# One modulation chunk for each k tile, and the order of the first loads, in a fused mLSTM and expert layer

## The diff under test

Each modulation chunk now holds shift and scale of one k tile for all eight input tiles (256 columns for each), so one product, one row copy of 256 columns and one turn of two blocks serve one k tile. Chunk U0 is laid out by k tile, loaded in parts into a buffer of its own outside the ring, and split into high and low parts piece by piece (512, 512 and 1,024 columns). The first constants' load carries columns 640 to 1,000 of 1,440 and the others come in two pieces behind the last modulation chunk. ScalarE writes the high parts of h directly from x * rstd (in place in xT), VectorE forms h itself with the same gain and bias and subtracts. TensorE runs the products with the high part of a k tile, a turn, the products with the low part, and a modulation product, in this order. Waits for the late constants (`d_late`) stand later in the kernel. Of the lines that the diff takes out, those of ScalarE, VectorE and TensorE are left out here: they stand in the kernel above.

```diff
+U0_PART = (slice(0, 512), slice(512, 1024), slice(1024, CH))
...
-            sp.dma_start(small[:, :], small_d).then_inc(d_const, 16)
+            sp.dma_start(small[:, C_ONE:S_WR], small_d[:, C_ONE:S_WR]).then_inc(d_const, 16)
             for k in range(0, KT, 2):
                 sp.dma_start(xT[:, k:k + 2, :], x_d[:, k:k + 2, :]).then_inc(d_tile[k // 2], 16)
-            sp.dma_start(wgr[:, :, :], wg_d).then_inc(d_wg, 16)
...
-            for c in range(N_DENSE):
+            for c in range(AT_M1, N_DENSE):
                 s = raw_slot(c)
                 sp.wait_ge(raw_free[s], raw_use(c) + 1)
                 if c == AT_A + 2:
                     sp.wait_ge(blk_ready, E_GL[1] + 1)
                 sp.dma_start(raw[s][:, :], wst_d[c, :, :]).then_inc(raw_full[s], 16)
+                if c == AT_M1:
+                    sp.dma_start(wgr[:, :, :], wg_d).then_inc(d_wg, 16)
+                    sp.dma_start(u0r[:, U0_PART[0]], wst_d[AT_U0, :, U0_PART[0]]).then_inc(d_wg, 16)
+                if c == AT_M1 + 2:
+                    rest = slice(U0_PART[1].start, CH)
+                    sp.dma_start(u0r[:, rest], wst_d[AT_U0, :, rest]).then_inc(d_u0, 16)
+                if c == AT_M1 + N_MOD1 - 1:
+                    for part in (slice(0, C_ONE), slice(S_WR, S_END)):
+                        sp.dma_start(small[:, part], small_d[:, part]).then_inc(d_late, 16)
...
+            act.preload_act_table_set(LN_EXP)
+            act.wait_ge(d_wg, 32)
             act.activation(wgh[:, :, :], wgr[:, :, :], ACT.Copy).then_inc(s_gw, 1)
...
+            def u0_hi(p):
+                if p:
+                    act.wait_ge(d_u0, 16)
+                act.activation(QH[0][:, U0_PART[p]], u0r[:, U0_PART[p]], ACT.Copy).then_inc(hi_ready, 1)
+            def mod_row(k):
+                chunk_used(act, AT_M1 + k)
+                if k >= 4:
+                    act.wait_ge(s_modT, k - 3)
+                act.activation(mrow1[:, k % 4, :], ps[:, 4, 0:2 * P], ACT.Copy).then_inc(s_mrow, 1)
+            def input_hi(k):
+                act.wait_ge(s_gain, k + 1)
+                for c, a, b in ((0, 0, TC), (1, TC, T)):
+                    act.activation(hhi[:, k, a:b], xT[:, k, a:b], ACT.Identity,
+                                   bias=mod[:, k, c:c + 1], scale=gain[:, k, c:c + 1]).then_inc(s_hhi, 1)
+            u0_hi(0)
             act.wait_ge(s_norm, 1)
             inv_rms(halves(rstd[:, :]), ps[:, 0:2, 0:HALF], D, s_norm)
...
+            input_hi(0)
+            mod_row(2)
+            input_hi(1)
+            u0_hi(1)
+            u0_hi(2)
+            input_hi(2)
+            for k in range(3, KT):
+                mod_row(k)
+                input_hi(k)
             split_hi(AT_U1, QH[1])
...
+            def u0_lo(p):
+                dve.wait_ge(hi_ready, p + 1)
+                part = U0_PART[p]
+                dve.tensor_tensor(QL[0][:, part], u0r[:, part], f32(QH[0][:, part]), ALU.subtract)\
+                   .then_inc(s_gw, 1)
+            def mod_row(k):
+                chunk_used(dve, AT_M1 + k)
+                dve.tensor_copy(mrow1[:, k % 4, :], ps[:, 4, 0:2 * P]).then_inc(s_mrow, 1)
             def normalise(k):
...
+                st.on(dve.tensor_tensor(xT[:, k, :], xT[:, k, :], rstd[:, :], ALU.mult))
+            def gains(k):
+                dve.wait_ge(s_modT, k + 1)
+                bias = col[:, B_MOD:B_MOD + 16].rearrange("p (s k) -> p s k", s=2)[:, :, k:k + 1]
+                st.do(dve.tensor_tensor(
+                    mod[:, 0:16, :].rearrange("p (s k) c -> p s k c", s=2)[:, :, k, :],
+                    ps[:, 5, 0:4].rearrange("p (s c) -> p s c", c=2), by(bias, [P, 2, 2]), ALU.add))
+                dve.scalar_tensor_tensor(gain[:, k, :], mod[:, 8 + k, :], 1.0,
+                                         by(col[:, G_1 + k:G_1 + k + 1], [P, 2]), ALU.add, ALU.mult)\
+                   .then_inc(s_gain, 1)
+            def modulated(k):
+                dve.wait_ge(s_gain, k + 1)
+                for c, a, b in ((0, 0, TC), (1, TC, T)):
+                    st.on(dve.tensor_scalar(hn[:, k, a:b], xT[:, k, a:b], gain[:, k, c:c + 1],
+                                            mod[:, k, c:c + 1], ALU.mult, ALU.add))
             def input_lo(k):
...
+                dve.wait_ge(s_hhi, 2 * k + 2)
+                st.wait()
                 dve.tensor_tensor(hlo[:, k, :], hn[:, k, :], f32(hhi[:, k, :]), ALU.subtract)\
                    .then_inc(s_hlo, 1)
+            u0_lo(0)
+            mod_row(0)
             dve.wait_ge(s_norm, 2)
...
+            normalise(0)
+            gains(0)
+            modulated(0)
+            mod_row(1)
+            normalise(1)
+            input_lo(0)
+            for k in range(1, KT):
+                gains(k)
+                modulated(k)
+                if k == 2:
+                    u0_lo(1)
+                if k < KT - 1:
+                    normalise(k + 1)
+                input_lo(k)
+                if k == 2:
+                    u0_lo(2)
             split_lo(AT_U1, QH[1], QL[1])
...
+            def mod_product(k):
+                if k:
+                    pe.wait_ge(s_mrow, k)
+                slot = raw_slot(AT_M1 + k)
+                pe.wait_ge(raw_full[slot], (raw_use(AT_M1 + k) + 1) * 16)
+                for kk in range(KT):
+                    g = kk % 4
                     last = nc.tensor.matmul(
...
+                        ps[32 * g:32 * g + 32, 4, 0:2 * P], csil[:, kk, :],
+                        raw[slot][:, kk * 2 * P:(kk + 1) * 2 * P], start=kk < 4, stop=kk >= 4,
+                        tile_position=(0, 32 * g))
                 last.then_inc(raw_free[slot], 1)
             def mod2_product(i):
...
+            def mod_turned(k):
+                if k:
+                    pe.wait_ge(s_gain, k)
+                pe.wait_ge(s_mrow, k + 1)
+                for b in range(2):
+                    last = mm(ps[:, 5, 2 * b:2 * b + 2], mrow1[:, k % 4, b * P:(b + 1) * P],
                               cst[:, C_CMB:C_CMB + 2], True, True)
                 last.then_inc(s_modT, 1)
                 last.then_inc(done, 1)
...
+            def outer_groups(k):
+                yield ([(ps[0:GP, 6 + a, 0:HALF], cut_half(a)) for a in range(2)],
+                       wgh[:, k, :], wgl[:, k, :], s_gate)
+                for b in range(2):
+                    o = (2 * k + b) * P
+                    yield ([(ps[:, 2 * b + a, 0:HALF], cut_half(a)) for a in range(2)],
+                           QH[0][:, o:o + P], QL[0][:, o:o + P], u_ready)
+            def outer_hi(k):
+                pe.wait_ge(s_hhi, 2 * k + 2)
+                if k in (0, 2, 4):
+                    pe.wait_ge(s_gw, 3 + k // 2)
+                for groups, hi, lo, _ in outer_groups(k):
+                    for out, part in groups:
+                        mm(out, hi, part(hhi[:, k, :]), k == 0, False)
+                    for out, part in groups:
+                        mm(out, lo, part(hhi[:, k, :]), False, False)
+            def outer_lo(k):
                 pe.wait_ge(s_hlo, k + 1)
...
+                for groups, hi, _, done in outer_groups(k):
+                    for out, part in groups:
+                        last = mm(out, hi, part(hlo[:, k, :]), False, k == KT - 1)
                     if k == KT - 1:
...
+                        last.then_inc(done, 1)
             pe.wait_ge(d_const, 16)
             square_sums(hn, s_sum1, s_norm)
             pe.wait_ge(s_csil, 3)
...
+            mod_product(0)
             mod_turned(0)
...
+            mod_product(1)
+            mod_turned(1)
+            mod_product(2)
             pe.wait_ge(s_norm, 2)
...
+            for k in range(KT):
+                outer_hi(k)
+                if k + 2 < KT:
+                    mod_turned(k + 2)
+                outer_lo(k)
+                if k + 3 < KT:
+                    mod_product(k + 3)
             pe.sem_inc(blk_ready, E_GL[0])
             chunk_split(AT_U1)
...
+            pe.wait_ge(s_gain, KT)
+            pe.wait_ge(s_mrow, KT)
...
-    wm1 = wm[:, 0:2 * D].reshape(2, 4, P, 2, 4, 2, P).transpose(4, 0, 2, 1, 3, 5, 6).reshape(8, P, CH)
+    wm1 = wm[:, 0:2 * D].reshape(KT, P, 2, KT, P).transpose(3, 1, 0, 2, 4).reshape(N_MOD1, P, CH)
...
+    wu0 = wu[:1].reshape(1, P, 2, KT, P).transpose(0, 1, 3, 2, 4).reshape(1, P, CH)
+    wst = np.concatenate([wu0, wm1, wu[1:], wl[N_O:N_O + N_GE], wq[:N_Q, 0], keys, wv[1:],
```

More of the change, by code:

```diff
@@ L67 @@
 N_DENSE = AT_OUT + N_OUT
-C_ID, C_ONE, C_FWD, C_BWD, C_STRICT, C_IOTA, C_NEGF, C_NEGB = (P * i for i in range(8))
-C_MF = 8 * P
+C_ID, C_STRICT, C_IOTA, C_NEGF, C_NEGB, C_ONE = (P * i for i in range(6))
+C_MF = 6 * P
 C_MB = C_MF + 1
@@ L83 @@
 B_IN, B_MOD, G_1, G_2, G_F, G_N, P_S, W_END = 0, 52, 100, 108, 116, 124, 132, 136
-S_COL = 1088
+S_COL = 832
 S_C = S_COL + W_END
@@ L124, in v_at @@
     return AT_V + i if i else k_at(N_K)
+EARLY = len(U0_PART) + 1
 def split_no(c):
     if c > AT_V:
-        return N_U + N_K + 1 + c - AT_V
```

(79 more changed lines are left out.)

## The computation

```python
mod = silu(c) @ w_mod + b_mod                      # one row for the prompt, one for the samples
shift1, scale1, gate1, shift2, scale2, gate2 = split(mod, 6)
h = rmsnorm(x, g_norm1) * (1 + scale1) + shift1    # (640, 1024)
proj = h @ w_in + b_in     # q, k, v, o, gates, u_pool, g_a, g_b
# behind it: bidirectional mLSTM, pooling branch, merge, w_out,
# second norm, two-level router, 16 SwiGLU experts (top 2), final norm
```

## Where the time went without the edit

| | us |
|---|---|
| median of three runs | 968.03 |
| lowest, highest | 966.66, 969.24 |
| profiled execution, its own time | 965.73 |
| its span in the profile | 963.9 |
| TensorE busy in the span | 929.9 (96%) |
| VectorE busy | 698.6 (72%) |
| ScalarE busy | 495.3 (51%) |

### Profiler output for the unedited kernel

One profiled execution on the slowest core, in us unless ns is written; L12 is line 12 of the kernel. 1 busy time (PEld: TensorE's weight loads), 2 busy tenths in 40 slices (PEclk: granted clock), 3 DMA queues, 4 the chain that ended last, 5 costly groups with the idle time before them and its releaser, 6 DMA issues.

```text
span 963.9 us, 14007 instructions
## 1 busy us (share of the span) xinstructions
PE 929.9 (96%) x5518; PEld 819.8 (85%) x5518; DVE 698.6 (72%) x895; ACT 495.3 (51%) x656; POOL 134.8 (14%) x141
## 2 busy tenths in 40 slices
PE   3999999999999999999999999989999999999986
PEld 1799999988788999999999988868888888888862
DVE  5398777649223478889454546369999999999998
ACT  5565442231222356666411232246788787887863
POOL 0000000089920111000000000020111111111100
PEclk9999999999999999999999999979999999999998
DMA  9812443287762342434382155159999999999964
GB/s 380 335 45 90 152 134 101 83 333 274 278 258 113 91 135 87 122 121 161 136 338 88 44 188 227 45 197 394 421 421 404 422 416 411 420 414 419 392 274 163
DMA packets 39201, 229.51 MB, mean 238 GB/s; under 512 B 4288, under 2 KB 4480, under 8 KB 18528
## 3 DMA queue, kind: packets, MB, share of 16 engines
q1 hardware_dynamic: 26496, 180.25, 47.6%
q0 software_dynamic: 10048, 41.70, 12.2%
q10 hardware_dynamic: 2592, 6.66, 1.8%
HBM read 205.94 MB, written 22.66 MB: 237 GB/s over the span
## 4 chain that ended last, share of the span: by engine, by line
PE 92%; DMA 4%; DVE 3%; ACT 1%; issue 0%; SPq 0%; DVEq 0%; POOLq 0%; ACTq 0%
PE ps L1919 86%; PE ps L2444 2%; PE ps L1975 2%; DMA h2scr<-ht 1%; DMA xT<-in_x 1%; PE ps L2472 1%; DMA raw<-in_wst 1%; PE ps L1964 1%; DMA xg<-h2scr,slot_rows 0%; PE ps L2286 0%; PE ps L2187 0%; DVE rowA L1874 0%; DVE xr L1877 0%; DVE xr L1881 0%; PE ps L2363 0%
## 5 line engine op out<-in xcount | busy, mean ns | idle before, releaser
L690 ACT ACTIVATE whi<-raw 128x2048 fp32r<-128x2048 f32 x19 | 36.3, 1912 | 96.6 <-PE ps L1919 63.7
L1919 PE MATMUL ps<-hhi,whi 128*128 128x320 f32 x352 | 81.2, 312 | 0.0
L1919 PE MATMUL ps<-hlo,whi 128*128 128x320 f32 x352 | 80.2, 309 | 0.0
L1919 PE MATMUL ps<-hhi,wlo 128*128 128x320 f32 x352 | 80.2, 309 | 0.0
L1730 DVE TENSOR_TENSOR olo<-raw,ohi 128x2048 fp32r<-128x2048 f32 x32 | 72.3, 2286 | 3.9 <-ACT ohi L1042 3.9
L1138 DVE TENSOR_TENSOR wlo<-raw,whi 128x2048 fp32r<-128x2048 f32 x19 | 43.9, 2311 | 42.0 <-ACT whi L690 42.0
L1730 DVE TENSOR_TENSOR wlo<-raw,whi 128x2048 fp32r<-128x2048 f32 x31 | 70.3, 2288 | 5.3 <-ACT whi L1042 4.7
L1042 ACT ACTIVATE whi<-raw 128x2048 fp32r<-128x2048 f32 x32 | 61.3, 1918 | 18.4 <-PE ps L1919 18.4
L1042 ACT ACTIVATE ohi<-raw 128x2048 fp32r<-128x2048 f32 x32 | 61.3, 1917 | 18.0 <-PE ps L1919 18.0
L1919 PEld LDWEIGHTS ps<-hhi,whi 128*128 128x128 f32 x352 | 58.6, 188 | 6.2 <-issue 5.0
L1919 PEld LDWEIGHTS ps<-hhi,wlo 128*128 128x128 f32 x352 | 58.9, 188 | 0.0
(11 more groups left out here) (424 smaller groups left out, 2551.3 us busy)
## 6 DMA issues: line engine op xcount, KB each, us to landing
raw<-in_wexp SPq DMA_DIRECT2D x64, 1024.0 KB, 9.0
raw<-in_wst SPq DMA_DIRECT2D x60, 1024.0 KB, 6.1
eraw<-in_wexp SPq DMA_DIRECT2D x32, 1024.0 KB, 8.8
nm<-negscr POOLq DMA_DIRECT2D x8, 640.0 KB, 7.1
wib<-wiscr POOLq DMA_DIRECT2D x8, 512.0 KB, 6.3
thscr<-gout ACTq DMA_DIRECT2D x12, 320.0 KB, 5.2
TH<-thscr POOLq DMA_DIRECT2D x3, 1280.0 KB, 7.4
xT<-in_x SPq DMA_DIRECT2D x4, 640.0 KB, 7.1
```

The lines of the kernel that those rows point to most:

```text
L690: act.activation(dst[:, :], raw[raw_slot(c)][:, :], ACT.Copy).then_inc(hi_ready, 1)
L1919: return nc.tensor.matmul(out, lhsT, rhs, start=start, stop=stop)
```

## On the chip

The edit hardly moved the run time (-0.27%).

| | before | changed |
|---|---|---|
| median, first set of runs | 968.12 us (20 runs, 966.26 to 972.18) | 965.92 us (20 runs, 961.93 to 968.62) |
| ratio to before, 95% interval | | 0.9973 (0.9962 to 0.9984) |
| median, second set of runs | 968.39 us (31 runs, 965.26 to 970.81) | 965.09 us (12 runs, 962.04 to 968.33) |
| ratio to before, 95% interval | | 0.9973 (0.9958 to 0.9987) |
| profiled execution, its own time | 965.73 us | 968.14 us; a second look 964.10 us |

What follows compares the result with a forecast made beforehand. The opening was taken as bound by loads and, behind them, a chain between engines. A 3.7 us earlier start, 0.9 moved behind it and a 0.7 stall gone were carried nearly whole to the end: 968.0 - 3.6 = 964.4 us, range 962.2 to 967.4.

Steps and rivals of the forecast that it cites:

- a gain of over 0.3%: Whole kernel: faster by over 0.3% had chance 0.60, within 0.3% 0.32, slower 0.08.
- 3.7 us of lead: Start of the gates: first high-part matmul near 22.3 us instead of 26.0, 3.7 us earlier.
- 0.9 given back: Behind the gates' start: one more half pair of modulation products moves there, costing 0.9 us.
- 0.7 of a stall won: Near 48 us: a stall of 0.7 us goes away.
- That step: Opening: one modulation chunk per k tile; the third lands near 18.7 us, where five had to land by 24.2.
- forecast 4.0: Gate k tiles: matmul 2.6 us plus product and turn make 4.0 us; ScalarE and VectorE need about 3.
- the sum ahead of the start: Opening: sums of squares end near 15.7 us, then product, turn and further steps bring the first high-part matmul near 22.3.
- the earlier x: Opening: 553 KB fewer constants ahead of x, 1.3 us; sums of squares start near 13.2 instead of 14.6.
- The second term: From 15.7 us: low-clock product 1.9; row, turn, gains 1.5; activations 1.2; TensorE's other work delays first high-part matmul to 22.3.
- The strongest way to the other side: First tiles: two at low clock, 2.6 us more each, and eight stalls of about 0.5 cost 9 us; kernel 973.

## Looking back

### Why the prediction was nearly right, and what it missed

The forecast was 964.4 us with a range of 962.2 to 967.4; the kernel took 965.92 us, 2.6 us less than before by the ratio where 3.6 were forecast. Chances leaned to a gain of over 0.3% and the measured one is 0.27%. The forecast's own terms, 3.7 us of lead, 0.9 given back and 0.7 of a stall won, make 3.5 and not 3.6 us.

**What gains the time.** One modulation chunk for each k tile: the gates' accumulation needs three chunks' products instead of four chunks', and none of the three is waited for, where the kernel before stood until 24.2 us for its fourth. The accumulation starts at 25.1 us in one profile of the changed kernel and at 22.8 in another, against 25.9 before. That step held in the profiles. The place of the pooling weights in the stream hardly matters: with them loaded ahead of the modulation chunks again the kernel took 966.6 us (ratio 0.9978, 0.9966 to 0.9990, beside 0.9973).

**What is given back behind the start.** Prediction: half a pair's product more, 0.9 us, less a stall of 0.7. In the traces five products of 1.00 us stand behind the start where two pairs of 1.85 stood: 5.0 - 3.7 = 1.3 us more, less the 0.65 us stall. From the start of the gates to the first product of the next stage, behind the pooling blocks:

| | start of gates | from there to next stage | next stage |
|---|---|---|---|
| before | 25.93 | 42.46 | 68.39 |
| before, extra products while x lands | 26.27 | 43.24 | 69.51 |
| changed, first profile | 25.09 | 43.93 | 69.02 |
| changed, second profile | 22.84 | 43.16 | 66.00 |
| changed, all constants ahead of x | 22.65 | 43.16 | 65.81 |
| changed, TensorE kept busy through the gaps | 21.69 | 43.15 | 64.84 |

So it costs 0.7 us, 0.5 more than forecast. A product of 16 short instructions takes 1.00 us and not half of 1.85. TensorE does not wait in the tiles (4.14 us each, forecast 4.0), as was said: ScalarE and VectorE keep up.

**The step that failed: the sum ahead of the start.** It has two terms. The first put 1.3 us on the earlier x. The sums of squares started 0.5 to 0.7 us earlier, not 1.3 (13.91 and 14.09 us against 14.58). In both kernels they start 6.4 us behind the landing of the second pair of x tiles, since VectorE's adds run without a break from there, and this pair landed only that much earlier. In the first 5 us the loads ran at 198 GB/s instead of 220, 110 KB less, which at 426 GB/s is 0.3 us of the difference; the rest is not explained. The second term, from the end of the sums to the first matmul of the gates, was forecast at 6.6 us with the low clock on one product only. It took 6.3 us in one profile, where the low clock ended behind the first product, and 8.7 in the other, where it held through three products, two turns and the first 1.6 us of tile 0 (which took 3.93 us instead of 3.14). Between these two the next stage moves by 3.02 us, with the same program. By the table the first profile is 0.63 us behind the kernel before, the second 2.39 us ahead of it. That the median, 2.2 to 3.3 us below in the two sets of runs, came into the forecast's range is in part luck: the forecast holds one clock history, and the executions have several. How often each occurs is not known, as only the profiled ones show their opening.

**The main cause of the measured outcome**, a gain smaller than the start promised: by needing less of the loads, the change turned the opening from a wait for a chunk into a chain of TensorE products, row copies and turns, whose length follows TensorE's clock, and TensorE comes into this chain idle. With small products of ones in every gap the clock stayed at 2.4 GHz, the start came at 21.7 us, the next stage at 64.84 instead of 66.00 or 69.02, and the kernel took 963.34 us (ratio 0.9951, 0.9934 to 0.9968, beside 0.9973, 0.9962 to 0.9984: the two intervals meet at the edge, so the traces carry this more than the times do). Its six executions lay within 2.3 us, twelve of the changed kernel within 6.3; but twelve with the pooling weights loaded first lay within 3.2 us, with a low clock in their profile, so the spread is weak evidence. With extra products only while x lands, the clock fell again behind a stretch in which TensorE was busy 1.6 of 3 us (granted clock 0.71), and the kernel took 964.53. In the kernel before the same extra products gave nothing (969.65 against 968.39, ratio 1.0013, 0.9999 to 1.0026): it waits for its second modulation chunk until 19.2 us in any case, the clock fell in these waits (granted 0.50 from 22 to 28 us), and its next stage came 1.1 us later. So the kernel before is not free of the clock either, but its start is bound from below by a chunk that lands at 24.2 us. The strongest way to the other side that the forecast named was this mechanism, at 9 us: 5.2 for two tiles at the low clock and the rest for stalls. There were no stalls in the tiles, and against a clock that holds the low clock costs 4.2 us in the worse of the two profiles (69.02 against 64.84) and 1.2 in the better, most of it ahead of the tiles. Nor is TensorE alone in this chain: at the full rate the second row copy waits for VectorE, which first normalises and modulates a tile (18.9 to 20.9 us in the second profile).

The Trainium skill, "TensorE: Matmul & The Clock Gate", Part 1: The HAM clock gate, says of the start of a kernel that the number of slow matmuls is "run-variable", because the window over which the chip judges activity runs on its own and is not started by the kernel. The two profiles of one program agree that it varies, with slow stretches that end between 18.4 and 19.0 us and at about 26.7 us. The same section puts the moment, for matmuls without gaps, within 500 ns either way; here, with gaps between short bursts, it moved by 7.7 us or more, and the measurement decides. It also tells the reader not to fit a particular number of slow matmuls, as the ramp costs under 1% of a typical span; that agrees in size (4.2 of 966 us in the worse profile), but here it is larger than the whole effect that was to be forecast.

What stays open: how much of the gain is the earlier x is not settled. With all constants ahead of x the median rose by 2.6 us (ratio 0.9990, 0.9977 to 1.0003, by which it is not shown to be faster than the kernel before at all), while x was only 0.3 to 0.5 us later and the profiled execution was the fastest of its set. Behind the opening the executions differ by up to 1.8 us more (from the next stage to the end 895.5 us before, 897.3 and 896.3 in the two looks). In the first look all of it lies in the router, where the stretch from its first product to the first one on `h2T` took 31.5 us, against 29.4 before and 29.6 in the second look. This is the clock again: it fell earlier there, and the same eight products on `ht` took 1.95 us in the first look, 1.07 before and 1.17 in the second. The rows of the kernel before and of the first look, TensorE alone:

```profile
620.00:630.00 10.00, 10.00 (x73) 0.99 0.07 12
```

```profile
620.00:630.00 10.00, 10.00 (x62) 0.88 0.01 2
```

As the two looks at one program differ in it, it comes with the execution and not with the change. The 0.8 us of the second look lie behind the router and are not explained.

### What to carry to other kernels

When a change takes a load out of the chain at a kernel's start, ask which engine's latency takes its place, and at which clock it runs there; price a serial chain of TensorE steps at both rates, and let the range hold both. Filling every gap of the chain with cheap products is worth trying where TensorE's own steps make up much of the chain; ahead of waits for loads that it left unfilled it brought nothing here. Where executions spread by more than the effect, take two profiles of one program before one is subtracted from the other, and compare them at a fixed mark early in the program.

### What the runs showed of the hardware

- The moment at which TensorE reached its full rate moved by 7.7 us or more between two executions of one program (between 18.4 and 19.0 us, and about 26.7 us), though its first matmul came at 14.1 and 13.9 us and its activity until 18.4 us was nearly the same.
- The granted clock read 1.00 from 16 to 25 us in an execution in which products took 1.9 us and not 1.0; where it read 0.50 (22 to 25 us with U0 loaded first) a product took 1.87. In these profiles the column read 1.00 ahead of its first change at either rate.
- The clock also fell again inside the opening, with no wait of TensorE longer than 1.4 us: it was granted at 0.71 behind a stretch in which TensorE was busy 1.61 of 3 us, and at 0.50 from 22 to 25 us in the kernel with U0 loaded first, behind waits of 0.54 and 0.71 us. In the second look at the changed kernel it held behind waits of 0.55 and 0.71 us. With all gaps filled, products and turns were at their short times from the sums' product (1.34 us) on.
- Late in the kernel the clock fell at different times in two executions of one program: the same eight products of the router took 1.95 us in one and 1.17 in the other.
